# A hybrid decoder block on eight cores: padded state sums over 128 rows, paired score products at the diagonal, another phase order

## The chip, the cores and the metric

The kernel runs on the 8 cores of one Trainium2 chip, each with its own half of one of the four sequences. The metric is the device time in microseconds of the slowest core. The engines are TensorE (PE in the profile), VectorE (DVE), ScalarE (ACT), GpSimd (POOL) and SyncE (SP), which run side by side and wait for each other by semaphores.

## The reference, cut

A decoder block: forgetting attention and HGRN2 heads in one mixing layer, then cross attention over a memory, then a gated ConvFFN, each with a residual and a layer norm. The change is in the mixing layer alone.

```
logits = q k^T / sqrt(64) + c_q - c_k, causal, softmax, times v        # 8 heads of 64
# HGRN2, 4 heads of 128 x 128, chunks of 64 positions
cum    = cumsum(log_f) in the chunk
o      = (causal scores with decay) v + (q * exp(cum)) state
k_dec  = k * exp(cum_last - cum)
state  = exp(cum_last) * state + k_dec^T v                             # one sum per chunk
```

## The kernel before

The mixing stage goes over 16 tiles n: 4 passes p (two attention heads and one HGRN2 head each), and in each pass 4 tiles j of 1024 positions, of which a core owns the last 512 as queries. For each tile TensorE projects keys, values, forget gates, queries and output gates (phases `k`, `vi`, `f`, `q`, `qr`, `g`), and runs attention in ticks t: one tick is one block of 128 keys against up to 512 queries for two heads. Phase `S` (`pe_scores`) makes the score products, `E` their exponentials on ScalarE, `V` (`pe_values`) the product with the values. A tile has 8j+8 ticks, 320 in all; the last four of a tile are the diagonal ones.

A score product contracts over the 64 rows of a head: head 0 lies in rows 0 to 63, head 1 in rows 64 to 127, and the two matmuls (L688) go to two PSUM banks. Two ticks' `S` stand next to each other in the order. On a diagonal tick, 96-row matmuls with `sel` (L695) add the decays and a 128-row one (L696) adds the causal mask, right behind that tick's products.

For HGRN2, `kd` holds the decayed keys of the tile. `T` (`pe_keys_turned`) turns them in eight 128x128 blocks, `T_d` (`dve_keys_turned`, L1234) copies them to `kdT`. `st` and `st_o` (`pe_sums`, `pe_sums_odd`) are the sums of k_dec^T v: the first one (s=0) over seven chunks, 3 matmuls of 128 rows and one of 64 (L897), the other nine one matmul each over the 64 rows of its chunk (L901), even chunks in rows 0 to 63, odd ones in rows 64 to 127. The odd ones wait until the even ones of the same bank have ended. `st` with k=2 also makes the small halo product L914, which writes partitions 64 to 127, and `ho` (`pe_halo_out`, L928) uses those 64 rows. `sc` makes the scores within chunks, `st_d` chains the states on VectorE, `sb` casts them on GpSimd, `o` puts the output together.

The order of the phases on every engine is written out by hand: `TABLE` has a time for each phase of each tile, relative to its pass, `timetable` sorts them to one plan, and every engine goes through its own phases in that order (`go`). Phases other than `S` and `V` take turns in PSUM banks 6 and 7 (`take`), each waiting until its bank has been emptied; `S` takes turns in banks 0 to 3, each waiting for the exponential two ticks before. The second stage (`post`) begins when all engines have ended the first.

Of the kernel before, what the change touches and what calls it, by code (L numbers as in the profile page):

```python
# [32 lines left out]
C_TRI = 0  # L33
# [33 lines left out]
     ("ho_d",): 24.027, ("o_d",): 25.843, ("ot",): 29.197, ("ot_d",): 30.344, ("ss",): 30.629, ("ss_d",): 31.59, ("comb",): 33.938,  # L67
# [7 lines left out]
     ("turn",): 29.823, ("turn_d",): 30.348, ("vw", 2): 31.887, ("mids",): 32.053, ("vw", 3): 32.879, ("ktl",): 33.608,  # L75
     ("e_neg",): 33.992, ("sb", 0): 34.101, ("ends",): 35.276, ("qt",): 35.403, ("T",): 35.483, ("T_d",): 35.538, ("vw", 4): 35.835,
     ("e_pos",): 35.882, ("sc_d",): 35.901, ("sb", 1): 36.054, ("sc",): 36.378, ("st", 0): 41.39, ("st", 1): 41.407,
     ("st_o", 0): 41.498, ("st_o", 1): 42.075, ("st_d", 0): 42.837, ("st_d", 1): 42.992, ("sb", 2): 43.037, ("st", 2): 43.099,
     ("st_d", 2): 43.339, ("st_o", 2): 43.619, ("ho",): 45.049, ("o",): 45.634, ("ho_d",): 46.535, ("o_d",): 47.781,
     ("ss_d",): 48.489, ("lg",): 48.669, ("ss",): 48.681, ("mixed",): 48.95, ("ot",): 49.852, ("comb",): 51.065, ("ot_d",): 51.335,  # L80
# [7 lines left out]
     ("g",): 49.126, ("tails",): 49.856, ("tail_e",): 50.096, ("sb", 0): 50.788, ("g_d",): 51.104, ("T",): 51.116, ("ends",): 51.195,  # L88
     ("T_d",): 51.685, ("vw", 2): 52.128, ("turn",): 52.669, ("turn_d",): 53.069, ("sb", 1): 53.349, ("mids",): 53.468,
     ("st_d", 0): 53.839, ("ktl",): 54.729, ("st", 0): 54.938, ("st_o", 0): 55.026, ("e_neg",): 55.988, ("vw", 3): 56.726,  # L90
     ("e_pos",): 56.974, ("lg",): 57.181, ("qt",): 57.572, ("sb", 2): 57.801, ("st", 1): 58.501, ("st_d", 1): 59.087,
     ("st_o", 1): 59.28, ("vw", 4): 59.462, ("sc_d",): 59.679, ("sc",): 59.913, ("st", 2): 60.124, ("st_d", 2): 60.945,
     ("st_o", 2): 61.51, ("ho_d",): 62, ("ho",): 62.998, ("mixed",): 63.931, ("vw", 5): 64.997, ("o_d",): 65.188, ("o",): 65.926,
     ("hs",): 69.526, ("vw", 6): 69.58, ("ss",): 69.686, ("hs_o",): 69.812, ("ss_d",): 70.545, ("hs_d",): 70.627, ("comb",): 71.013,
     ("hx",): 71.168, ("hv",): 74.78, ("hv_d",): 75.8, ("eu",): 75.89, ("gain",): 77.423, ("ht_d",): 78.259, ("ht",): 78.882,
     ("ot",): 80.633, ("ot_d",): 80.646},
    {("vi", 0, 1): -31.109, ("vi", 0, 0): -30.164, ("vi_d", 0, 1): -29.908, ("vi_d", 0, 0): -28.809, ("k", 0): -28.432,
# [261 lines left out]
def build_program():  # L359
# [20 lines left out]
    with ExitStack() as es:  # L380
# [51 lines left out]
        def mix():  # L432
            with ExitStack() as es_m:
# [112 lines left out]
                def take(e, phase, drained, *event):  # L546
# [120 lines left out]
                def pe_scores(e, t):  # L667
# [9 lines left out]
                    if p == 0 and s == 8 * j + 4:  # L677
                        e.wait_ge(*t_sb.past(j))
                        if j == 0:
                            e.wait_ge(*sel_in.past())  # L680
# [1389 lines left out]
```

## Time and profile before

| | us |
|---|---|
| three runs | 1406.99, 1412.32, 1624.79; median 1412.32 |
| profiled execution | 1407.13; span of its slowest core 1405.6 |
| spans of its eight cores | 1393.7 to 1405.6 |
| granted TensorE clock of its cores | 0.982 to 0.988 |
| TensorE busy in the span | 1308.6 (93%) |
| VectorE | 936.9 (67%) |
| ScalarE | 842.0 (60%) |
| GpSimd | 335.3 (24%) |

The profile is one execution, read on core 7, the slowest. Times are counted from the first instruction. A busy TensorE isn't TensorE at its peak: matmuls overlap, and a matmul's time in a row (0.2 to 0.4 us) is much longer than the distance to the next one. How fast it goes is read from the distances of starts.

### The profile page before, as it was taken

The page shows a single profiled execution, that of the slowest core. Times are in us where ns is not written, and L with a number is a line of the kernel's source. Part 1 is how long each engine was busy: PE and PEld are TensorE (multiplying, and loading weights), DVE is VectorE, ACT ScalarE, POOL GpSimd, SP SyncE. Part 2 cuts the span into 40 slices and gives each one's busy share as a digit, 9 for nine tenths or more (in the row PEclk, how much of TensorE's full clock was granted, in tenths as well). Part 3 has the DMA queues.
Part 4 walks back from the last instruction along what each step waited for, and adds up shares of the span by engine and source line. Part 5 has one row for each costly group of instructions (what it writes and reads, how often), then busy time and mean ns, then how long its engine had stood idle before and what let it go on. Part 6 is the DMA issues. An engine that isn't in the chain of part 4 may idle for free.

```text
span 1405.6 us, 32943 instructions; the slowest of 8 cores (1393.7 to 1405.6 us)
## 1 busy us (share of the span) xinstructions
PE 1308.6 (93%) x10709; PEld 751.8 (53%) x10709; DVE 936.9 (67%) x1808; ACT 842.0 (60%) x1301; POOL 335.3 (24%) x372
## 2 busy tenths in 40 slices
PE   2899999999999999998499998999999999999997
PEld 1565656655655566555255554445555555554443
DVE  1677775776667756774288555988888888854434
ACT  0267776776677776887267654886666666641111
POOL 1212331322123321221111010005555444420000
PEclk9999999999999999998799999999999999999999
DMA  9742532632533313303466330334444221213343
GB/s 144 117 74 38 86 59 37 111 62 45 90 60 73 63 32 61 62 2 62 110 158 161 83 61 16 130 141 76 76 76 76 46 46 31 46 46 111 100 120 105
DMA packets 30963, 108.67 MB, mean 77 GB/s; under 512 B 3688, under 2 KB 4072, under 8 KB 25680
## 3 DMA queue, kind: packets, MB, share of 16 engines
q0 software_dynamic: 20704, 69.61, 30.1%
q1 hardware_dynamic: 10096, 36.95, 7.9%
q8 instruction: 94, 1.54, 0.4%
q14 instruction: 69, 0.57, 0.1%
HBM read 159.37 MB, written 16.78 MB: 125 GB/s over the span
## 4 chain that ended last, share of the span: by engine, by line
PE 47%; DMA 1%; issue 1%; ACT 1%; DVE 1%; DVEq 0%; POOL 0%; ACTq 0%; POOLq 0%
PE pp L1686 14%; PE pp L1636 12%; PE ps L1686 7%; PE ps L1636 6%; PE pp L1660 3%; DMA at_WU<-wslab 1%; PE ps L1646 1%; PE ps L1660 1%; PE pp L1588 1%; PE ps L1588 0%; PE pp L1603 0%; ACT at_junk L1748 0%; PE pp L1671 0%; DVE at_y L1878 0%; ACT at_xb L1760 0%
## 5 line engine op out<-in xcount | busy, mean ns | idle before, releaser
L976 ACT ACTIVATE sb_PT<-pp 128x1024 bf16<-128x1024 f32 x256 | 251.1, 1021 | 105.2 <-PE pp L688 104.5
L1686 PE MATMUL pp<-at_XT,at_WU 128*128 128x413 bf16 (+1 forms) x1168 | 210.9, 338 | 0.9 <-DVE at_TA L1959 0.9
L1577 POOL TENSOR_TENSOR at_H<-at_TG,at_TA 128x411 bf16<-128x411 f32 (+1 forms) x110 | 116.4, 1058 | 240.7 <-ACT at_TG L1835 240.6
L1686 PEld LDWEIGHTS pp<-at_XT,at_WU 128*128 128x128 bf16 x1168 | 113.8, 98 | 91.6 <-issue 1.3
L780 PE MATMUL ps<-sb_WA,at_xb 128*128 128x256 bf16 x1024 | 123.7, 275 | 1.9 <-DVE sb_oh L1285 0.5
L1959 DVE SCALAR_TENSOR_TENSOR at_TG<-pp,sb_pp,at_TG 128x411 f32<-128x411 f32 (+1 forms) x146 | 93.6, 641 | 34.0 <-ACT at_TG L1827 34.0
L721 PE MATMUL ps<-sb_Vw,sb_PT 128*128 128x65 bf16 x2048 | 103.7, 195 | 8.8 <-DVE sb_On L1348 5.9
L721 PEld LDWEIGHTS ps<-sb_Vw,sb_PT 128*128 128x128 bf16 x2048 | 85.8, 98 | 48.6 <-issue 30.5
L1686 PE MATMUL ps<-at_XT,at_WU 128*128 128x413 bf16 (+1 forms) x592 | 109.8, 338 | 0.0
L780 PEld LDWEIGHTS ps<-sb_WA,at_xb 128*128 128x128 bf16 x1024 | 97.3, 99 | 20.4 <-issue 7.4
L1636 PE MATMUL pp<-at_WD,at_H 128*128 128x512 bf16 x484 | 105.4, 379 | 0.0
L688 PE MATMUL pp<-sb_QT,sb_KT 64*128 64x512 bf16 (+3 forms) x640 | 103.3, 374 | 2.2 <-ACT sb_PT L976 1.7
L1959 DVE SCALAR_TENSOR_TENSOR at_TA<-pp,sb_pp,at_TA 128x411 f32<-128x411 f32 (+1 forms) x146 | 92.9, 636 | 5.4 <-ACT at_TA L1827 5.4
L1748 ACT ACTIVATE at_junk<-at_yo,at_st 128x1024 bf16<-128x1024 f32 x16 | 18.4, 1151 | 121.1 <-DVE at_st L1882 121.1
L638 POOL TENSOR_TENSOR sb_Sbf<-sb_Sal,sb_el 128x512 bf16<-128x512 f32 (+1 forms) x48 | 42.6, 896 | 196.9 <-DVE sb_Sal L1274 196.7
L1686 PEld LDWEIGHTS ps<-at_XT,at_WU 128*128 128x128 bf16 x592 | 57.7, 98 | 45.8
L1827 ACT ACTIVATE at_TG<-pp,sb_pp 128x411 f32<-128x411 f32 (+1 forms) x73 | 50.8, 696 | 48.4 <-PE pp L1686 48.4
L1512 POOL DMA_DIRECT2D at_WU<-wslab x76 | 41.5, 549 | 157.5 <-PE pp L1588 52.2
L1636 PEld LDWEIGHTS pp<-at_WD,at_H 128*128 128x128 bf16 x484 | 47.3, 98 | 57.1
L980 ACT ACTIVATE sb_PT<-pp,sb_Bk 128x512 bf16<-128x512 f32 (+3 forms) x128 | 57.9, 529 | 25.5 <-PE pp L696 25.4
L1748 ACT ACTIVATE at_junk<-at_y,at_st 128x1024 bf16<-128x1024 f32 (+1 forms) x34 | 39.1, 1151 | 40.9 <-DVE at_st L1882 40.8
L790 PE MATMUL ps<-at_xb,sb_WB 128*128 128x512 bf16 x256 | 61.4, 385 | 1.9 <-DMA sb_WB<-winB 0.8
(261 smaller groups left out, 2479.2 us busy)
## 6 DMA issues: line engine op xcount, KB each, us to landing
at_xb<-xP POOLq DMA_DIRECT2D x32, 1024.0 KB, 10.4
at_WU<-wslab POOLq DMA_DIRECT2D x76, 256.0 KB, 4.7
at_xin<-xn SPq DMA_DIRECT2D x16, 512.0 KB, 4.3
x2s<-at_X SPq DMA_DIRECT2D x16, 512.0 KB, 2.6
at_xo_in<-x2s SPq DMA_DIRECT2D x16, 512.0 KB, 5.3
out<-at_xo SPq DMA_DIRECT2D x15, 512.0 KB, 3.7
at_WD<-w_down POOLq DMA_DIRECT2D x22, 256.0 KB, 4.2
sb_WB<-winB POOLq DMA_DIRECT2D x4, 1024.0 KB, 17.4
```

The lines of the kernel that those rows point to most:

```text
L688: mm = e.matmul(ps[i[x]][:, 0:512 - off], KT[p % 2][r, 128 * kt:128 * kt + 128], QT[n % 2][r, off:512], start=True, stop=not diag)
L721: mm = e.matmul(ps[4 + x][:, 65 * q:65 * q + 65], PT[t % (NPT // 2)][:, x, 128 * q - off:128 * q - off + 128], v[:, x, :], start=(s == 0), ...
L780: mm = e.matmul(pt[:, 256 * t:256 * t + 256], x_of(n, k)[:, c, 256 * half + 128 * t:256 * half + 128 * t + 128], WA[p % 2][:, c, 128:384], ...
L790: mm = e.matmul(pt[:, :], WB[p % 2][:, c, 0:128], x_of(n, k)[:, c, :], start=(c == 0), stop=(c == NCH - 1))
L976: e.activation(out=P[:].rearrange("p x n -> p (x n)"), in_=pairs[t % 2][:], func=AF.Exp, scale=0.125).then_inc(*p_exp(t, 1))
L980: e.activation(out=P[:, x, 0:512 - off], in_=ps[2 * (t % 2) + x][:, 0:512 - off], func=AF.Exp, scale=0.125, bias=Bk[j][:, kt, 2 * p + x:2 ...
L1577: e.tensor_tensor(out=H[:, i, 411 * j:411 * j + m], in0=TG[k][:, 0:m], in1=TA[k][:, 0:m], op=ALU.mult).then_inc(*gated(i, j))
L1636: mm = e.matmul(ps[i][0:n, :], lhsT, wgt[:, c, half * 512:(half + 1) * 512], start=(c == 0), stop=(c == nk - 1))
L1660: mm = e.matmul(ps[i][:, 0:w], G[h][:, c, mt * 128:(mt + 1) * 128], XT[:, c, c0:c0 + w], start=(c == 0), stop=(c == NCH - 1))
L1686: mm = e.matmul(ps[k][:, 0:w], WU[n % 4][:, c, :], XT[:, c, 411 * j:411 * j + w], start=(c == 0), stop=(c == NCH - 1))
L1748: e.activation(out=junk[0:n, :], in_=yb[0:n, :], func=AF.Square, bias=s[0:n, 2:3], accum_out=s[0:n, 3:4]).then_inc(*stat("sq", ln, t))
L1959: e.scalar_tensor_tensor(out=buf[:, 0:m], in0=ps[ring.of.get(("u", i, j, br), 0)][:, c0:c0 + m], scalar=pp[:, cw:cw + 1], in1=buf[:, 0:m], ...
```

## The change

- `kdT` keeps the first three turned blocks. A new buffer `kdH` has two copies of the other five, the even one with zeros in rows 64 to 127, the odd one with zeros in rows 0 to 63. Every state sum contracts over 128 rows. `T_d` is three copies instead of one. `kdH` and 64 new columns of `ktl` are set to zero once at the start.
- The halo product L914 writes all 128 partitions, from 128 columns of `ktl`, of which the first 64 are zero; `sth` and L928 take all 128 rows.
- At a pair of diagonal ticks the products of both come first and then the decays and masks of both. Both ticks' waits for their banks come ahead of the first product.
- All times of `TABLE` are new. It has the same phases. 135 of 332 take the other one of banks 6 and 7.

```diff
-                ktl = M("ktl", [128, 576], BF16)
+                ktl = M("ktl", [128, 640], BF16)
-                kdT = M("kdT", [128, 8, 128], BF16)
+                kdT = M("kdT", [128, 3, 128], BF16)
+                kdH = M("kdH", [128, 2, 5, 128], BF16)
...
                 def pe_scores(e, t):
...
+                    diag = step(n, s)[2]
+                    if diag and t % 2:
+                        for u in (t - 1, t):
+                            pe_decays(e, u)
+                        return
...
+                    pe_products(e, t)
+                    if diag:
+                        pe_products(e, t + 1)
+
+                def pe_products(e, t):
...
                     for x in range(2):
                         i[x], before = sring.next(p_exp, *exp_of(t, x))
+                        sbank[t, x] = ps[i[x]]
                         if before:
                             e.wait_ge(*before[0].past(*before[1]))
...
+                def pe_decays(e, t):
...
+                    for x in range(2):
+                        h = 2 * p + x
+                        e.matmul(sbank[t, x][:, 0:512 - off], sel[:, 128 * h:128 * h + 128], F2[j][:, off:512], start=False, stop=False)
+                        e.matmul(sbank[t, x][:, 0:128], ident, cst[:, C_TRI:C_TRI + 128], start=False, stop=True).then_inc(*s_ps(t, x))
...
-                        mm = e.matmul(pt[:, 128 * t:128 * t + 128], ktl[:, 64 + 128 * t:192 + 128 * t], qt[:, 2 + 128 * t:130 + 128 * t])
+                        mm = e.matmul(pt[:, 128 * t:128 * t + 128], ktl[:, 128 + 128 * t:256 + 128 * t], qt[:, 2 + 128 * t:130 + 128 * t])
...
-                            r = slice(0, 128 if t < 3 else 64)
-                            mm = e.matmul(pt, kdT[r, t, :], v[r, t, :], start=(t == 0), stop=(t == 3))
+                            mm = e.matmul(pt, kdT[:, t, :] if t < 3 else kdH[:, 0, 0, :], v[:, t, :], start=(t == 0), stop=(t == 3))
...
-                        r = slice(64 * (c % 2), 64 * (c % 2) + 64)
-                        mm = e.matmul(pt, kdT[r, c // 2, :], v[r, c // 2, :])
+                        mm = e.matmul(pt, kdH[:, c % 2, c // 2 - 3, :], v[:, c // 2, :])
...
-                        mm = e.matmul(bank("st", n, 2)[64:128, 256:258], ktl[:, 0:64], qt[:, 0:2])
+                        mm = e.matmul(bank("st", n, 2)[:, 256:258], ktl[:, 0:128], qt[:, 0:2])
...
-                    e.matmul(pt[:, 260:262], vt[n % 2][64:128, 3, :], sth[64:128, :], start=True, stop=False)
+                    e.matmul(pt[:, 260:262], vt[n % 2][:, 3, :], sth[:], start=True, stop=False)
...
-                    e.tensor_copy(out=kdT[:].rearrange("p t n -> p (t n)"), in_=pb[bank_of["T", n]][:, :]).then_inc(*kdT_sb(n))
+                    turned = pb[bank_of["T", n]]
+                    e.tensor_copy(out=kdT[:].rearrange("p t n -> p (t n)"), in_=turned[:, 0:384])
+                    e.tensor_copy(out=kdH[0:64, 0].rearrange("p t n -> p (t n)"), in_=turned[0:64, 384:1024])
+                    e.tensor_copy(out=kdH[64:128, 1].rearrange("p t n -> p (t n)"), in_=turned[64:128, 384:1024]).then_inc(*kdT_sb(n))
...
+                    e.memset(kdH[:], 0.0)
+                    e.memset(ktl[:, 0:64], 0.0)
```

## Rows read from the trace of the kernel before

**Rows 1.** Windows: time, busy (instructions) PE, PEld, DVE, ACT, POOL, granted clock, DMA

```profile
13.00:60.00 47.00, 30.49 (x277) 18.70 (x278) 20.49 (x52) 8.71 (x14) 5.90 (x5) 0.98 0.84 133
60.00:630.00 570.00, 547.08 (x6045) 343.91 (x6043) 396.52 (x839) 401.25 (x536) 144.20 (x134) 0.99 0.36 61
630.00:645.00 15.00, 11.88 (x135) 7.06 (x133) 7.41 (x18) 11.39 (x16) 4.68 (x4) 0.77 0.73 141
645.00:683.00 38.00, 25.50 (x393) 16.92 (x391) 16.12 (x44) 24.86 (x36) 4.98 (x5) 0.87 0.01 2
```

**Rows 2.** Waits of all engines, 0 to 690: who for whom, us, times, longest

```profile
ACT sb_PT L976 <- PE pp L688: 104.5, 93, 3.8
...
ACT sb_PT L980 <- PE pp L696: 25.4, 20, 3.6
```

**Rows 3.** Waits of TensorE alone, 0 to 683, same columns

```profile
PE ps L734 <- DMA at_xb<-xP: 25.3, 2, 13.6
PE ps L721 <- DVE sb_On L1348: 5.9, 8, 1.9
...
PE pp L688 <- ACT sb_PT L976: 1.7, 6, 0.3
...
PE ps L897 <- DVE sb_kdT L1234: 0.9, 1, 0.9
```

**Rows 4.** TensorE's timeline, 304 to 315: start, us, what, shape, count

```profile
304.17 0.39 PE L688 MATMUL pp<-sb_QT,sb_KT 64*128 64x512 bf16 x1
304.23 0.22 PE L901 MATMUL ps<-sb_vt,sb_kdT 64*128 64x128 bf16 x1
...
311.63 0.41 PE L721 MATMUL ps<-sb_Vw,sb_PT 128*128 128x65 bf16 x8
311.97 0.61 PE L688 MATMUL pp<-sb_QT,sb_KT 64*128 64x512 bf16 x4
312.51 0.42 PE L721 MATMUL ps<-sb_Vw,sb_PT 128*128 128x65 bf16 x8
312.76 1.89 PE L799 MATMUL ps<-at_xb,sb_WB 128*128 128x512 bf16 x8
314.49 0.41 PE L721 MATMUL ps<-sb_Vw,sb_PT 128*128 128x65 bf16 x8
```

**Rows 5.** TensorE's timeline at a diagonal pair

```profile
318.85 0.22 PE L696 MATMUL pp<-sb_cst 128*128 128x128 bf16 x1
318.91 0.38 PE L695 MATMUL pp<-sb_F,sb_sel 96*128 96x512 bf16 x1
319.13 0.22 PE L696 MATMUL pp<-sb_cst 128*128 128x128 bf16 x1
319.28 0.34 PE L688 MATMUL pp<-sb_QT,sb_KT 64*128 64x384 bf16 x2
319.55 0.34 PE L695 MATMUL pp<-sb_F,sb_sel 96*128 96x384 bf16 x1
```

**Rows 6.** TensorE's timeline around the halo product, two places

```profile
62.07 0.19 PE L914 MATMUL ps<-sb_qt,sb_ktl 128*64 128x2 bf16 x1
62.41 0.21 PE L901 MATMUL ps<-sb_vt,sb_kdT 64*128 64x128 bf16 x1
...
317.62 0.19 PE L914 MATMUL ps<-sb_qt,sb_ktl 128*64 128x2 bf16 x1
317.75 0.42 PE L721 MATMUL ps<-sb_Vw,sb_PT 128*128 128x65 bf16 x8
```

**Rows 7.** TensorE's groups, 0 to 700: count, busy, mean ns, idle before, releaser

```profile
L901 PE MATMUL ps<-sb_vt,sb_kdT 64*128 64x128 bf16 x144 | 23.2, 219 | 4.4 <-DVE sb_stb L1253 1.2 <-DVE sb_Sal L1274 1.1
```

**Rows 8.** VectorE's groups, 0 to 690, same columns

```profile
L1234 DVE COPY sb_kdT<-ps 128x1024 bf16<-128x1024 bf16 x16 | 11.0, 688 | 3.8 <-PE ps L877 1.9 <-issue 1.7
...
L1354 DVE COPY sb_A<-ps 128x512 bf16<-128x512 bf16 x16 | 6.8, 422 | 4.6 <-PE ps L835 4.2
```

More of the change, by code:

```diff
@@ L97 @@
-    {("vi", 0, 1): -31.109, ("vi", 0, 0): -30.164, ("vi_d", 0, 1): -29.908, ("vi_d", 0, 0): -28.809, ("k", 0): -28.432,
-     ("k_d", 0): -28.147, ("g_d",): -26.517, ("g",): -25.761, ("vi_d", 1, 1): -25.638, ("f_d", 0): -24.409, ("vi", 1, 1): -23.68,
[4 rows of a table removed]
-     ("T_d",): -11.838, ("sb", 2): -11.531, ("ktl",): -10.629, ("e_neg",): -10.311, ("ends",): -9.848, ("st", 0): -9.475,
-     ("st_o", 0): -9.074, ("st_d", 0): -8.575, ("vw", 0): -8.077, ("sb", 1): -7.619, ("st", 1): -7.579, ("st_o", 1): -7.157,
-     ("st_d", 1): -6.226, ("e_pos",): -5.574, ("sc",): -4.509, ("qt",): -4.467, ("sc_d",): -4.075, ("lg",): -3.806,
-     ("load_p",): 0.031, ("st", 2): 2.727, ("st_o", 2): 2.743, ("st_d", 2): 3.028, ("ho",): 3.079, ("ho_d",): 3.747, ("o",): 4.165,
-     ("o_d",): 4.613, ("mixed",): 6.835, ("ot",): 9.741, ("ot_d",): 10.742, ("ss",): 10.802, ("ss_d",): 11.291, ("comb",): 13.87,
-     ("eu",): 17.703, ("gain",): 18.746},
@@ L145 @@
-    {("vi", 0, 1): -31.525, ("vi_d", 0, 1): -30.925, ("vi", 0, 0): -30.136, ("vi_d", 0, 0): -30.032, ("k_d", 0): -28.844,
-     ("k", 0): -28.239, ("g",): -25.881, ("g_d",): -24.548, ("vi", 1, 1): -23.377, ("f", 0): -23.245, ("f", 1): -22.979,
-     ("vi_d", 1, 1): -22.456, ("f_d", 0): -22.203, ("f_d", 1): -21.791, ("q_d",): -20.433, ("s1",): -20.367, ("kf",): -19.757,
[3 rows of a table removed]
-     ("st_o", 0): -10.258, ("ends",): -9.889, ("e_neg",): -9.758, ("mids",): -9.305, ("hp_d",): -9.253, ("st", 1): -8.935,
-     ("st_o", 1): -8.502, ("T_d",): -8.269, ("e_pos",): -7.775, ("st_d", 0): -7.292, ("st_d", 1): -6.934, ("ktl",): -6.455,
-     ("vw", 0): -6.004, ("qt",): -5.431, ("sc",): -4.352, ("sc_d",): -4.307, ("sb", 1): -2.478, ("sb", 0): -1.759, ("sb", 2): -0.476,
-     ("lg",): -0.034, ("st", 2): 1.065, ("st_o", 2): 2.792, ("ho",): 3.034, ("st_d", 2): 3.594, ("ho_d",): 3.709, ("o",): 4.635,
-     ("o_d",): 5.066, ("ot",): 9.779, ("ot_d",): 11.816, ("ss",): 12.374, ("comb",): 13.754, ("ss_d",): 13.886, ("mixed",): 17.23,
-     ("eu",): 17.409, ("gain",): 19.667},
@@ L180 @@
-    {("mh",): 26.203, ("vi", 0, 1): 28.488, ("vi", 0, 0): 29.073, ("f", 0): 29.564, ("vi_d", 0, 1): 29.759, ("vi_d", 0, 0): 29.825,
-     ("f_d", 0): 30.228, ("qr",): 31.636, ("qr_d",): 32.171, ("f", 1): 33.225, ("f_d", 1): 34.467, ("vi_d", 1, 1): 35.185,
-     ("vi", 1, 1): 35.321, ("k", 1): 35.946, ("s1",): 36.015, ("k", 0): 36.119, ("s2",): 36.441, ("k_d", 1): 36.962, ("s3",): 37.157,
-     ("s4",): 37.161, ("k_d", 0): 37.253, ("g",): 37.546, ("sum",): 37.579, ("kf",): 37.764, ("g_d",): 37.904, ("tails",): 38.122,
-     ("mids",): 38.218, ("vw", 0): 38.42, ("q_d",): 39.23, ("kd",): 39.808, ("vi_d", 1, 0): 40.226, ("q",): 40.61,
-     ("tail_e",): 41.398, ("vi", 1, 0): 41.601, ("ktl",): 41.658, ("e_pos",): 41.991, ("ends",): 43.37, ("e_neg",): 43.842,
[6 rows of a table removed]
-     ("comb",): 71.696, ("eu",): 77.012, ("gain",): 78.784, ("ot",): 80.905, ("ot_d",): 83.069},
@@ new lines @@
+    {("vi", 0, 1): 28.729, ("vi_d", 0, 1): 29.479, ("vi_d", 0, 0): 29.582, ("f_d", 0): 29.641, ("vi", 0, 0): 29.787,
[4 rows of a table added]
+     ("vi", 1, 0): 41.449, ("vw", 0): 41.709, ("mids",): 42.139, ("q_d",): 42.152, ("vi_d", 1, 0): 42.486, ("e_neg",): 43.595,
+     ("ktl",): 43.626, ("T",): 43.915, ("st", 0): 44.658, ("T_d",): 45.037, ("e_pos",): 45.104, ("st_o", 0): 45.763,
+     ("ends",): 46.118, ("qt",): 47.305, ("mh",): 47.747, ("st_d", 0): 47.747, ("sc",): 47.969, ("sc_d",): 48.384, ("st", 1): 49.021,
+     ("st_o", 1): 49.187, ("st_d", 1): 49.685, ("sb", 2): 49.883, ("st", 2): 51.389, ("lg",): 51.393, ("vw", 1): 51.94,
+     ("st_o", 2): 52.163, ("st_d", 2): 52.542, ("ho_d",): 53.706, ("ho",): 54.448, ("vw", 2): 54.675, ("o_d",): 56.494,
+     ("vw", 3): 56.831, ("o",): 58.925, ("hs_d",): 59.553, ("vw", 4): 60.793, ("hs",): 61.115, ("hs_o",): 61.823, ("hv",): 63.375,
+     ("hx",): 63.859, ("ss",): 64.238, ("ss_d",): 65.763, ("hv_d",): 66.458, ("vw", 5): 66.474, ("ht",): 68.485, ("comb",): 69.029,
+     ("eu",): 69.508, ("ht_d",): 71.332, ("vw", 6): 71.516, ("mixed",): 71.976, ("gain",): 75.312, ("ot_d",): 80.905,
+     ("ot",): 80.989},
@@ new lines @@
+    {("vi", 0, 1): -31.988, ("vi_d", 0, 1): -30.639, ("vi", 0, 0): -29.544, ("k", 0): -28.684, ("vi_d", 0, 0): -28.283,
+     ("k_d", 0): -27.69, ("g",): -25.714, ("g_d",): -25.475, ("load_p",): -25.29, ("vi_d", 1, 1): -24.714, ("vi", 1, 1): -24.552,
[4 rows of a table added]
+     ("mids",): -10.163, ("st_o", 0): -10.042, ("k_d", 1): -9.945, ("e_pos",): -8.518, ("hp_d",): -8.302, ("T_d",): -8.189,
+     ("e_neg",): -7.99, ("st", 1): -7.86, ("st_d", 0): -7.755, ("st_o", 1): -7.481, ("st_d", 1): -7.438, ("sb", 0): -6.678,
+     ("vw", 0): -6.025, ("ktl",): -6.021, ("qt",): -5.516, ("lg",): -4.513, ("sc",): -4.179, ("sc_d",): -2.467, ("sb", 1): -0.207,
+     ("st", 2): 1.335, ("st_d", 2): 2.799, ("sb", 2): 2.97, ("st_o", 2): 3.064, ("ho",): 4.034, ("o",): 4.832, ("ho_d",): 5.098,
+     ("o_d",): 6.244, ("ot",): 10.242, ("ot_d",): 11.845, ("ss",): 12.525, ("ss_d",): 13.882, ("mixed",): 14.956, ("comb",): 15.771,
+     ("eu",): 17.749, ("gain",): 18.689},
@@ new lines @@
+    {("k", 0): -14.097, ("vi", 0, 0): -10.877, ("k_d", 0): -9.867, ("vi_d", 0, 0): -7.897, ("vi", 0, 1): -7.407, ("f", 0): -5.488,
+     ("vi_d", 0, 1): -5.171, ("f_d", 0): -4.923, ("qr",): -4.071, ("vw", 0): -2.884, ("vi", 1, 1): -2.879, ("qr_d",): -2.271,
+     ("q",): -1.484, ("vi_d", 1, 1): -1.264, ("q_d",): -0.441, ("g",): -0.211, ("g_d",): 0.813, ("f", 1): 1.302, ("f_d", 1): 2.642,
+     ("k", 1): 3.848, ("s1",): 3.973, ("s2",): 4.28, ("k_d", 1): 4.697, ("vw", 1): 5.547, ("s3",): 5.825, ("s4",): 5.891,
+     ("vi", 1, 0): 6.121, ("sum",): 7.924, ("vi_d", 1, 0): 8.09, ("kf",): 8.994, ("tails",): 9.978, ("mids",): 11.211,
[3 rows of a table added]
+     ("st_o", 2): 20.261, ("st_d", 1): 20.487, ("st_d", 2): 20.581, ("st_o", 1): 20.654, ("ho",): 21.347, ("ho_d",): 21.489,
+     ("sb", 2): 22.774, ("o",): 24.554, ("o_d",): 25.661, ("ss",): 25.771, ("lg",): 25.79, ("ss_d",): 26.637, ("comb",): 28.227,
+     ("gain",): 35.349, ("eu",): 36.208, ("mixed",): 36.212, ("ot_d",): 36.367, ("ot",): 36.755},
[4 rows of a table added]
+     ("k", 1): 24.068, ("k_d", 1): 25.448, ("kd",): 25.794, ("sum",): 25.913, ("qr",): 26.699, ("tails",): 27.849, ("qr_d",): 28.014,
+     ("mids",): 28.239, ("vw", 2): 28.347, ("tail_e",): 29.323, ("e_neg",): 29.66, ("ktl",): 30.095, ("e_pos",): 30.143,
[3 rows of a table added]
+     ("st", 2): 42.207, ("st_o", 2): 42.877, ("ho_d",): 43.205, ("ho",): 43.409, ("o",): 44.359, ("o_d",): 46.184, ("ss_d",): 47.422,
+     ("mixed",): 48.04, ("ss",): 48.222, ("ot_d",): 49.979, ("ot",): 50.57, ("comb",): 50.958, ("eu",): 53.703, ("gain",): 53.77},
@@ new lines @@
+    {("mh",): 18.104, ("vi", 0, 1): 27.277, ("vi", 0, 0): 28.357, ("vi_d", 0, 1): 28.982, ("f", 0): 29.825, ("vi_d", 0, 0): 29.946,
+     ("f_d", 0): 30.287, ("qr_d",): 31.138, ("qr",): 31.644, ("f_d", 1): 33.723, ("f", 1): 34.279, ("vi_d", 1, 1): 35.289,
[3 rows of a table added]
+     ("vi", 1, 0): 41.505, ("tail_e",): 41.884, ("ktl",): 42.269, ("ends",): 43.563, ("T",): 43.823, ("e_neg",): 43.978,
[4 rows of a table added]
+     ("hs",): 59.812, ("hs_d",): 60.518, ("hs_o",): 61.4, ("vw", 4): 61.467, ("ss",): 62.52, ("ss_d",): 64.061, ("hv_d",): 64.497,
+     ("mixed",): 64.501, ("hv",): 65.365, ("ht_d",): 65.578, ("hx",): 65.699, ("vw", 5): 65.866, ("ht",): 66.84, ("vw", 6): 69.111,
+     ("comb",): 73.899, ("eu",): 75.382, ("gain",): 79.945, ("ot",): 81.361, ("ot_d",): 81.736},
[5 rows of a table added]
+     ("k_d", 1): -15.243, ("tail_e",): -14.181, ("k", 1): -14.119, ("ends",): -13.421, ("mids",): -13.384, ("T_d",): -12.453,
+     ("T",): -11.738, ("ktl",): -11.268, ("e_neg",): -10.791, ("hp_d",): -10.771, ("e_pos",): -10.468, ("qt",): -10.117,
[3 rows of a table added]
+     ("o_d",): 7.588, ("ot",): 12.357, ("ss",): 13.894, ("ss_d",): 14.689, ("ot_d",): 15.314, ("comb",): 19.152, ("mixed",): 20.102,
+     ("gain",): 21.417, ("eu",): 21.694},
@@ L554, in mix @@
                 seen = set()
+                sbank = {}
                 def once(e, signal, *event):
@@ L676, in pe_scores @@
                         e.wait_ge(*proj.past("k", n, 1))
[L677 to L680, printed above, removed]
+                    pe_products(e, t)
+                    if diag:
+                        pe_products(e, t + 1)
+                def pe_products(e, t):
+                    n, s = STEPS[t]
+                    p, j = n // 4, n % 4
+                    kt, off, diag = step(n, s)
                     i = [0, 0]
@@ L691, in pe_scores @@
                             mm.then_inc(*s_ps(t, x))
-                    if diag:
-                        for x in range(2):
-                            h = 2 * p + x
-                            e.matmul(ps[i[x]][:, 0:512 - off], sel[:, 128 * h:128 * h + 128], F2[j][:, off:512], start=False, stop=False)
-                            e.matmul(ps[i[x]][:, 0:128], ident, cst[:, C_TRI:C_TRI + 128], start=False, stop=True).then_inc(*s_ps(t, x))
+                def pe_decays(e, t):
+                    n, s = STEPS[t]
+                    p, j = n // 4, n % 4
+                    off = step(n, s)[1]
+                    if p == 0 and s == 8 * j + 4:
+                        e.wait_ge(*t_sb.past(j))
+                        if j == 0:
+                            e.wait_ge(*sel_in.past())
+                    for x in range(2):
+                        h = 2 * p + x
+                        e.matmul(sbank[t, x][:, 0:512 - off], sel[:, 128 * h:128 * h + 128], F2[j][:, off:512], start=False, stop=False)
+                        e.matmul(sbank[t, x][:, 0:128], ident, cst[:, C_TRI:C_TRI + 128], start=False, stop=True).then_inc(*s_ps(t, x))
                 def pe_values(e, t):
@@ L1225, in dve_ktl @@
                     e.wait_ge(*kfac.past(n))
-                    e.tensor_tensor(out=ktl[:], in0=R1[:, 448:1024], in1=En[:], op=ALU.mult).then_inc(*ktld(n))
+                    e.tensor_tensor(out=ktl[:, 64:640], in0=R1[:, 448:1024], in1=En[:], op=ALU.mult).then_inc(*ktld(n))
                 def dve_keys_turned(e, n):
@@ L1278, in dve_states @@
                             e.wait_ge(*ho_ps.past(n - 1))
-                        e.tensor_tensor(out=sth[64:128, :], in0=bank("st", n, 2)[64:128, 256:258], in1=cst[64:128, C_HH:C_HH + 2],
+                        e.tensor_tensor(out=sth[:], in0=bank("st", n, 2)[:, 256:258], in1=cst[:, C_HH:C_HH + 2],
                                         op=ALU.mult).then_inc(*hsd(n))
```

159 lines of the change are left out of this document (69 added, 90 removed), and 175 rows, old and new, of the table TABLE.

## The prediction

> **What bounds the kernel now.** I read the windows by stage first [rows 1]. From 60 to 630 us TensorE is busy 547 of 570 us, VectorE 397 and ScalarE 401. The opening (13 to 60) and the tail of the mixing stage (630 to 683) are not full: 30 of 47, then 37 of 53. From 683 on is the second stage, which the diff leaves alone. So between 60 and 630 an engine's time counts fully only on TensorE. The waits say the same from the other side [rows 2]: ScalarE stood 104.5 and 25.4 us waiting for score products, while TensorE stood only 1.7 us before the products for ScalarE, and 5.9 us for the longest of its other waits, the one for x (25.3) aside [rows 3].
>
> But a busy TensorE isn't one at its peak, so the next view is its timeline [rows 4]. The reader should look at starts. Eight value products (L721, 65 columns) are followed 0.25 us later by a projection (312.51 to 312.76), but 0.34 us later by score products of 64 rows (311.63 to 311.97): 0.09 more. The four score products run as two pairs side by side, so two times 512 columns; a projection's eight such matmuls start 0.216 us apart (1.73 us from 312.76 to 314.49 over 8). That makes 0.43 us, yet the next 128-row matmul comes 0.54 us later (311.97 to 312.51): 0.11 more. Going into and out of the 64-row form costs 0.20 us, 0.10 us for each switch. The 96-row matmuls (L695) are no switch: L696 to L695 takes 0.06 us, what 128 columns need (318.85 to 318.91) [rows 5].
>
> At a diagonal pair the kernel goes in, out, in, out: from L696 to the second tick's products is 0.15 us instead of 0.06 (319.13 to 319.28), and from two products of 384 columns, side by side, to L695 0.27 instead of 0.16 (319.28 to 319.55) [rows 5]. The halo sum L914 writes 64 partitions and switches too: its 2 columns hold the next matmul back by 0.13 (317.62 to 317.75) [rows 6].
>
> **The change part by part.** I went along TensorE's order as each timetable sorts it and counted changes between 128 (or 96), 64, 8 rows and the 64-partition output. Before: 502. After: 332, of which 160 visits to the 64-row form, 320 switches, are the score pairs themselves and can't go. Of the 170 that go, 64 are the second entry and exit at the 32 diagonal pairs; some 106 are of the state sums and halo products, seven phases for each of 16 tiles, of which about half were already beside score products. With the old order and the new matmuls it would be 330, so the redrawn order takes nothing more here. Price: 170 x 0.10 = 17.0 us less.
>
> *Padding.* A 128-row matmul of 128 columns issues in 0.06 us (318.85 to 318.91 [rows 5]), and a 64-row one can't take less than its columns, so the padded rows as such are free. But a 64-row sum can run beside a 64-row score product: the one at 304.17, of 512 columns, is followed by a sum 0.06 later, not 0.22 [rows 4]. The order has some 50 such neighbourhoods, 0.056 each: 2.8 us lost. Were all 160 sums (144 at L901 [rows 7], 16 at L897 by the code) hidden so today, it would be 9.0; were none, 0. The Trainium skill (TensorE: Matmul & The Clock Gate, Part 3) puts the gain of small-row matmuls in their running side by side, and so speaks against padding; the sum by it would be the 9.0 bound.
>
> *Order of even and odd sums.* `st_o` still waits for the end of `st`. Where they stand next to each other TensorE waits: 0.34 us from L914 to L901 (62.07 to 62.41) against 0.13 to a value product [rows 6], so 0.2 to 0.3. In the old order 16 of 48 pairs have under 0.3 us of other work between, in the new one 29. Weighted by how much is missing: 2 us lost. Bounds 0 and 13 x 0.3 = 3.9.
>
> *VectorE.* The copy of the turned keys was one of 128x1024, 0.688 us [rows 8]. Now it is 384, 640 and 640 columns. 128x512 of the same type takes 0.422 [rows 8], so a column costs 0.52 ns and an instruction 0.156: 0.36 + 0.49 + 0.49 = 1.33 us, 0.64 more, x16 = 10.3 us of VectorE. It has room (397 of 570), so it isn't a bound. It is on the path from `T` to `st` though: the new order leaves 0.5 us of other matmuls there at n=7 and 1.6 to 1.7 at n=0, 11 and 15, where 1.33 plus the end of `T` is needed; the others have 2.4 to 11.5. About 1.2 us at n=7, little at the three, and what queues behind on VectorE (the casts that free banks 6 and 7 for the next projection): 2 us lost. Bounds 0 and 10.3. The key product `ktl` keeps its 576 columns; `sth` goes from 64 to 128 partitions, of which the shape of the instruction (2 columns) shows no cost; the two memsets, 1280 and 64 columns, are about 1.0 us by the same price and lie before 13.6 us, until when x is awaited [rows 3]; without that cover they'd cost this 1.0.
>
> *Both ticks' products first.* Now the first tick's bias matmuls wait for the banks of the second too, thus for ScalarE's exponentials of two ticks ago. ScalarE is in order and works on those anyway; behind the stall stands all of TensorE, and ScalarE then waits up to 0.4 us for its first bias matmul. TensorE waited 1.7 us in six times for such a bank [rows 3]. Taken at 0, bounds 0 and 32 x 0.3 = 9.6 were it to wait each time.
>
> *Order.* The phases are the same 1041 on TensorE; 11 move five places or more, most in the last tile (`sc`, `ho`, `st`). On ScalarE it is mostly `lg`, on VectorE `vw` and `comb`. On POOL `mh` 3 passes `kf` and `kd` of tile 14, and `load_w` passes one `sb`; `load_p` 2 and 3 move by 7 and 4 places. POOL was busy 144 of 570 us [rows 1], so a load a few places later is hidden by the time that x lies ready; without that it could cost what the opening shows for x, up to 13.6 us [rows 3]. These loads bring the weights of a whole pass and are issued long before it. Taken at 0, bounds 6 us either way: TensorE's longest sum of waits for VectorE at one line in [rows 3] is of that size. The clock belongs here: between 630 and 645, where TensorE has waits, 0.77 was granted, so part of it ran at the 1.2 GHz level and 15 x 0.23 = 3.5 us of clock is missing; from 645 to 683 it was 0.87 [rows 1]. One more stretch like the first is 3.5 us.
>
> *Where the cover ends.* About 28 of the 170 switches lie in the opening and the tail, where TensorE waits for others: half of these are no gain, 1.5 us.
>
> Sum: -17.0 + 2.8 + 2.0 + 2.0 + 1.5 = -8.7 us. The profiled execution took 1407.1 (span 1405.6 and 1.5 around it), so 1398.4; I say 1398. The median of the three runs shown is 1412.3 and their fastest 1407.0; against the median the same sum would end near 1403, which is in the range.
>
> **The rivals.**
> A, likeliest (0.58): TensorE stays the bound and gives back half of what the switches cost: 1392 to 1404.
> B, more (0.22): the redrawn order also closes small waits, and the copies stay hidden. Then -17 + 2.8 - 6 = -20, 1387. For it: the waits for VectorE are many and small, and the order is free to close them. Against: VectorE gets 10 us more.
> C, nothing (0.12): the switches were cover for VectorE and ScalarE, and TensorE now waits where it drained. 1407. For it: both are at 70% from 60 to 630 [rows 1]. Against: it is ScalarE that waits (130 us [rows 2]).
> D, slower (0.08): the longer copy lands on the path of each tile. The place is `T` to `st`; it decides once less than 1.5 us of other matmuls is between them and VectorE comes late to it by a queue of its own. 10.3 us for the copies, 3.9 for adjacent sums, 9 for all overlap lost, and two more stretches like that of 630 to 645 (7 us), less 17: +13, 1420. Against: in the trace TensorE waited 0.9 us for that copy in all [rows 3].
> The skill's rule against padding gives +9.0 in place of 2.8: 1404.6, inside A and C; chance 0.1, held within them.
>
> **How the numbers follow.** The range 1386 to 1410 holds A, C and two thirds of B: it leaves D and the fast end of B, under 0.2. Faster by over 2%, about what a measurement of this kernel can tell from no change, would be under 1384: 0.05 out of B. Slower by over 2% would be over 1440: 0.02 out of D. The rest, 0.93, is within.
>
> **What would show it.** In the profile after: L721 to L688 and back still costs 0.20 us; the sums are 128*128 and 0.056 apart with no gap before them; a diagonal pair has one entry, so L696 is followed by L695 of the next tick in 0.06; three copies of 0.36, 0.49, 0.49; the mixing stage ends near 674 instead of 683, the second stage keeps its 723 us. I am wrong if 64-row products still stand alone beside padded sums with new gaps before L897 or the sums, if waits for the copy grow past 5 us, or if the second stage moves by more than 3.

## The result and the profile after

The changed kernel takes 0.9962 of the time of the kernel before, with a 95% interval of 0.9953 to 0.9971: 5.4 us less of some 1410 (medians 1404.24 against 1409.89 over 15 runs each). Now and then either kernel runs with the cores of a die at a lower granted clock (one changed run took 1602.60 us, at 0.81 to 0.83), and every ratio here compares only the runs without that. The gain forecast was 8.7 us, so it came, but too small. Of the 5.8 us between the 1398.4 of the forecast's sum and 1404.24, 3.1 are gain that did not come, and 2.8 are its starting point: the profiled execution of before, 1407.1, was faster than the median. The profiled execution of the changed kernel took 1403.46 us; its slowest core is now core 5.

First the windows by stage, core 5 of the changed kernel, columns as in [rows 1], and its longest stretch on core 7:

```profile
13.00:60.00 47.00, 30.35 (x274) 18.61 (x275) 20.07 (x50) 8.72 (x14) 4.56 (x3) 1.00 0.69 113
60.00:630.00 570.00, 540.93 (x6086) 346.23 (x6084) 405.62 (x874) 403.27 (x541) 144.06 (x140) 0.99 0.42 64
630.00:645.00 15.00, 11.86 (x128) 7.27 (x128) 7.04 (x17) 11.87 (x14) 1.08 (x1) 0.66 0.68 125
645.00:683.00 38.00, 25.71 (x374) 15.84 (x371) 15.91 (x43) 21.95 (x33) 7.74 (x10) 0.83 0.05 17
...
60.00:630.00 570.00, 540.03 (x6101) 345.67 (x6098) 407.64 (x883) 405.72 (x545) 145.22 (x139) 0.99 0.39 65
```

[rows 1] are of core 7, so core 7 is the one to compare. In the same 570 us its TensorE does more matmuls (6101 against 6045) and is busy 7 us less; VectorE is busy 11 us more. So work moved forward, but not by all that the switches gave. The stage's last matmul (the squares of the halo outputs, L952, now L969) starts at 670.6 us as a mean over the eight cores, at 674.3 before. From there to the end it is 725.2 us, before 724.8. So all of the gain of these two executions, 3.7 us, is in the mixing stage, as forecast, and what is missing is missing there.

TensorE's timeline, changed kernel, two places, with [rows 5] and [rows 6] beside it:

```profile
310.65 0.41 PE L740 MATMUL ps<-sb_Vw,sb_PT 128*128 128x65 bf16 x8
310.99 0.60 PE L699 MATMUL pp<-sb_QT,sb_KT 64*128 64x512 bf16 x4
311.53 1.92 PE L799 MATMUL ps<-sb_WA,at_xb 128*128 128x256 bf16 x16
313.29 0.22 PE L918 MATMUL ps<-sb_vt,sb_kdH 128*128 128x128 bf16 x1
313.34 0.17 PE L931 MATMUL ps<-sb_qt,sb_ktl 128*128 128x2 bf16 x1
313.66 0.22 PE L918 MATMUL ps<-sb_vt,sb_kdH 128*128 128x128 bf16 x1 [0.15 <-PE ps L931]
313.79 0.65 PE L740 MATMUL ps<-sb_Vw,sb_PT 128*128 128x65 bf16 x16
314.37 0.55 PE L699 MATMUL pp<-sb_QT,sb_KT 64*128 64x512 bf16 x4
314.85 0.39 PE L714 MATMUL pp<-sb_F,sb_sel 96*128 96x512 bf16 x1
...
315.36 0.22 PE L715 MATMUL pp<-sb_cst 128*128 128x128 bf16 x1
315.42 0.33 PE L714 MATMUL pp<-sb_F,sb_sel 96*128 96x384 bf16 x1
```

A visit to the 64-row form still costs 0.34 and 0.54, as in [rows 4]. The diagonal pair has one visit (314.37 to 314.85); from the first tick's mask to the second tick's decays is 0.06 us (315.36 to 315.42), where [rows 5] had 0.15 and 0.27. The halo product L931 is 0.05 behind the sum ahead of it. But the odd sum behind L931 comes 0.32 us later (313.34 to 313.66), about as late as the 0.34 of [rows 6], and the profile names what it waits for: TensorE itself, at L931. The wait that stood beside the switch is there without it.

The Trainium skill (TensorEngine Tiling, Key Properties) says that changing the tiling mode drains TensorE. By it a padded product should follow a 128-row matmul with no gap, and the trace agrees: L931 starts 0.05 us behind the sum.

VectorE's groups after, columns as in [rows 8]:

```profile
L1254 DVE COPY sb_kdH<-ps 64x640 bf16<-64x640 bf16 x16 | 7.9, 494 | 0.2
L1253 DVE COPY sb_kdH<-ps 64x640 bf16<-64x640 bf16 x16 | 7.5, 472 | 0.0
...
L1252 DVE COPY sb_kdT<-ps 128x384 bf16<-128x384 bf16 x16 | 5.7, 356 | 9.0 <-PE ps L896 8.2 <-issue 0.6
```

0.356 + 0.472 + 0.494 = 1.32 us against the 1.33 forecast and the 0.688 of [rows 8]. The work was priced right.

**Where the time went.** For each matmul of the mixing stage I took the distance of its end to the end of the one before. Between matmuls of one form the median distance in the trace of before is 216 ns for 512 columns, 56 for 128 and 25 for 8, and that much of each distance is the matmul itself. An entry to the 64-row form adds 103 ns and an exit 106, again as medians. So up to 104 ns of the rest went to a switch where the form changes, and what was left to a wait (over 250 ns), to small rests, or to stretches at 1.2 GHz. Means of the eight cores of one profiled execution each, in us:

| kernel | switches | overlap of 64-row matmuls | waits over 250 ns | at 1.2 GHz | stage in all |
|---|---|---|---|---|---|
| before | 50.0 | -63.2 | 52.9 | 13.2 | 661.0 |
| changed | 33.1 | -61.8 | 62.0 | 15.9 | 657.3 |
| pair_only | 43.6 | -63.1 | 54.2 | 12.4 | 656.6 |
| pad_only | 39.5 | -62.3 | 64.3 | 13.4 | 661.9 |
| new_order_only | 55.5 | -62.7 | 50.7 | 15.7 | 666.0 |
| new_order_pair | 48.7 | -62.5 | 50.2 | 18.0 | 662.1 |
| one_copy_nowait | 33.3 | -62.0 | 57.9 | 11.2 | 646.7 |

The switches gave 16.9 us. The overlap took 1.4 back, waits 9.1 and slow clock 2.7; that leaves 3.7, the change of this stage in these two executions. As a switch is capped at 104 ns in this account, its column is close to a count times a price; it bears out the count of 170, and the medians bear out the price. What made the waits is the question of the experiments.

### The profile page after: what moved, and what is told of

The parts are those of the page before. It is cut to its first block, busy times and chain, and to the rows that moved or that the text cites. A ratio compares the mean times of both kernels' runs of the same rounds, so it can differ in the third digit from the quotient of the medians.

```text
span 1401.8 us, 32977 instructions; the slowest of 8 cores (1388.7 to 1401.8 us)
## 1 busy us (share of the span) xinstructions
PE 1299.7 (93%) x10709; PEld 752.3 (54%) x10709; DVE 945.8 (67%) x1842; ACT 841.5 (60%) x1301; POOL 330.2 (24%) x372
## 4 chain that ended last, share of the span: by engine, by line
PE 47%; DMA 1%; issue 1%; ACT 1%; DVE 1%; DVEq 0%; POOL 0%; ACTq 0%; POOLq 0%
PE pp L1708 14%; PE pp L1658 12%; PE ps L1708 7%; PE ps L1658 6%; PE pp L1682 3%; DMA at_WU<-wslab 1%; PE ps L1668 1%; PE ps L1682 1%; PE pp L1610 1%; PE ps L1610 0%; ACT at_junk L1770 0%; PE pp L1625 0%; PE pp L1693 0%; DVE at_y L1900 0%; ACT at_xb L1782 0%
## 5 line engine op out<-in xcount | busy, mean ns | idle before, releaser
L699 PE MATMUL pp<-sb_QT,sb_KT 64*128 64x512 bf16 (+3 forms) x640 | 98.0, 372 | 3.2 <-ACT sb_PT L993 1.9
L997 ACT ACTIVATE sb_PT<-pp,sb_Bk 128x512 bf16<-128x512 f32 (+3 forms) x128 | 57.9, 531 | 27.1 <-PE pp L715 27.0
L809 PE MATMUL ps<-at_xb,sb_WB 128*128 128x512 bf16 x256 | 61.8, 386 | 2.7 <-DMA sb_WB<-winB 2.3
```

The lines of the kernel that those rows point to most:

```text
L699: mm = e.matmul(ps[i[x]][:, 0:512 - off], KT[p % 2][r, 128 * kt:128 * kt + 128], QT[n % 2][r, off:512], start=True, stop=not diag)
L809: mm = e.matmul(pt[:, :], WB[p % 2][:, c, 0:128], x_of(n, k)[:, c, :], start=(c == 0), stop=(c == NCH - 1))
L997: e.activation(out=P[:, x, 0:512 - off], in_=ps[2 * (t % 2) + x][:, 0:512 - off], func=AF.Exp, scale=0.125, bias=Bk[j][:, kt, 2 * p + x:2 ...
```

## The experiments

A kernel's ratio is its median time over that of the kernel before, timed beside it. Its 95% interval stands in brackets; the difference of two such ratios is good to some 2 us.

**One part at a time, in the old order and in the new.** Four kernels. pair_only is the kernel before with the new `pe_scores`:

```diff
-                    if diag:
-                        for x in range(2):
-                            e.matmul(... sel ...); e.matmul(... ident ...)
+                    if diag and t % 2:
+                        for u in (t - 1, t):
+                            pe_decays(e, u)
+                        return
+                    pe_products(e, t)
+                    if diag:
+                        pe_products(e, t + 1)
```

> The kernel before with one edit, both diagonal ticks' products first, in the old order. It takes 64 of the 502 switches away: 6.4 us less, ratio 0.9955, and the count of 64-row entries falls by 32. If the rival is right that the double wait for banks gives it back (TensorE then stands before the second tick's products for ScalarE), the wait for the exponential grows by some 5 us and the ratio is 0.999 to 1.000.

Measured: 0.9973 (0.9961 to 0.9984), 3.8 us less. The 6.4 us of switches are there (50.0 to 43.6), but 2.6 us came back. By the same account TensorE's delays over 60 ns before a score product rose from 5.0 us in 21 places to 7.4 us in 35, and 2.0 of these 2.4 us stand before a product that follows another one, inside a visit. That is the double wait for the banks; the other waits hardly moved. (By the code, the second tick's waits stand behind the first tick's products and ahead of its bias matmuls, not ahead of the first product, as the list of the change has it.) Neither case as written: the wait is real and costs less than half of the gain.

pad_only has the padded buffers, three copies, 128-row sums and wider halo products of the diff, and nothing else:

```diff
-                        r = slice(64 * (c % 2), 64 * (c % 2) + 64)
-                        mm = e.matmul(pt, kdT[r, c // 2, :], v[r, c // 2, :])
+                        mm = e.matmul(pt, kdH[:, c % 2, c // 2 - 3, :], v[:, c // 2, :])
```

> The kernel before with padded sums, padded halo products and three copies instead of one, in the old order and with the old diagonal ticks. Some 106 switches less (10.6 us), 1.4 to 2.8 us of overlap lost. Theory 1, the longer copies and VectorE's 10 us are what gives the gain back: ratio 0.998 to 1.001. Theory 2, they are hidden and it is the redrawn order that costs: 0.994 to 0.996.

Measured: 1.0010 (0.9999 to 1.0022). In the old order padding is worth nothing: 10.5 us of switches gone, 11.4 us of waits come, and neither reordering nor pairing is in it. So the waits are made by padding or by what comes with it. (old_order, below, against pair_only says the same with pairing in both: 0.9986 and 0.9973.)

old_order is the changed kernel with the old `TABLE`:

> The changed kernel with the table of the kernel before. 330 switches, as few as with the new table (332). Theory 1 (copies on VectorE's queue): as the changed kernel or slower, ratio 0.996 to 0.999, waits over 0.25 us on TensorE at 60 us or more. Theory 2 (the new order adds the waits): 0.991 to 0.993, those waits near the 53 us of before.

Measured: 0.9986 (0.9972 to 1.0000), waits of 66.1 us. The redrawn order isn't what holds the gain down: it is worth 3.4 us of the 5.4.

new_order_only is the kernel before with the new `TABLE`:

> The kernel before with nothing but the new table. By its order 558 switches instead of 502: 5.6 us more from these. Theory 2 (the new order also adds waits): ratio 1.007 to 1.010. Theory 1 (the new order closes waits, at the price of switches that no longer exist after the change): 1.000 to 1.003.

Measured: 1.0024 (1.0014 to 1.0035), 3.4 us more. Its switches cost 55.5 us (5.5 more, where 56 more were counted in the order), and its waits 2.2 less. The new order puts sums where they fit best once they are no switches: it costs without the padding and pays with it.

**What in the padding makes the waits.** one_copy takes the two half copies away. The padding is left out with them: the sums take in the neighbouring chunk.

```diff
-                    e.tensor_copy(out=kdT..., in_=turned[:, 0:384])
-                    e.tensor_copy(out=kdH[0:64, 0]..., in_=turned[0:64, 384:1024])
-                    e.tensor_copy(out=kdH[64:128, 1]..., in_=turned[64:128, 384:1024])
+                    e.tensor_copy(out=kdT..., in_=turned[:, :])
```

> The changed kernel with one copy of 128x1024 of the turned keys, as before the change; the sums take all 128 rows of it, so that the neighbouring chunk is added in (part of the computation changed: the zero padding is left out). Theory 1, the 0.64 us more of VectorE time per tile is what gives the gain back: some 8 to 10 us less than the changed kernel, ratio to before 0.989 to 0.991, waits over 0.25 us on TensorE back near 53 us. Rival, the waits come from something else in the padding (the even and odd sums one after the other, the wider halo product): 0.995 to 0.996, as the changed kernel.

Measured: 0.9928 (0.9915 to 0.9940). Against the changed kernel that is 4.8 us for 10.2 us of VectorE's time. Theory 1 holds in kind, but not for all of what is missing: half of the 8 to 10 us expected. Against new_order_pair (below), which has the same order and the same one copy but 64-row sums, one_copy is 9.6 us faster where 15.6 us of switches are gone.

one_copy_behind adds a memset of 0.658 us (the profile's mean of 16) behind the copy and its signal:

```diff
+                    if n:
+                        e.wait_ge(*idle_d.past(n - 1))
+                    e.memset(scratch[:], 0.0).then_inc(*idle_d(n))
```

> one_copy with a memset of 0.6 us on VectorE right behind the copy and its signal, so the state sums get their keys as early as in one_copy but all that is behind on VectorE comes as late as in the changed kernel. The padding is left out as in one_copy. If the copies cost through VectorE's queue: as the changed kernel, 0.995 to 0.997. If they cost on the path from the turned keys to the sums: as one_copy, 0.989 to 0.991.

Measured: 0.9946 (0.9931 to 0.9961), 2.5 us above one_copy and 2.3 below the changed kernel. It is between the two, and the intervals overlap on both sides: VectorE's queue is perhaps half of it, the other half this run doesn't tell. Its profiled execution was the fastest of its six (1399.09, median 1401.93), so its trace doesn't show the cost either. The signal of the last copy also frees the bank of `T` for the next phase; here it comes as early as in one_copy, and no run takes that apart from the rest.

no_even_wait is the changed kernel without one line in `pe_sums_odd`. All sums now use all rows, and TensorE makes them in program order.

```diff
                 def pe_sums_odd(e, n, k):
-                    e.wait_ge(*st_ps.past("e", n, k))
```

> The changed kernel without the wait of the odd sums for the even ones, which 128-row matmuls in program order don't need. Its 29 adjacent groups cost 0.2 to 0.3 us each by the prediction, and 48 in all wait for one semaphore: 4 to 6 us less than the changed kernel, ratio to before 0.992 to 0.993. Rival, that these waits only stand in for later ones on the same chain (VectorE's states): 0.996.

Measured: 0.9924 (0.9910 to 0.9938), 10.7 us less than before and 5.4 less than the changed kernel. TensorE's timeline of this kernel (core 1), at the place shown above for the changed one:

```profile
313.21 0.22 PE L918 MATMUL ps<-sb_vt,sb_kdH 128*128 128x128 bf16 x1
313.26 0.17 PE L931 MATMUL ps<-sb_qt,sb_ktl 128*128 128x2 bf16 x1
313.29 0.22 PE L918 MATMUL ps<-sb_vt,sb_kdH 128*128 128x128 bf16 x1
313.35 0.65 PE L740 MATMUL ps<-sb_Vw,sb_PT 128*128 128x65 bf16 x16
```

The odd sum starts 0.03 us behind L931, not 0.32. The delays over 60 ns before all sums fall from 11.8 us in 37 places to 5.9 in 14, so the time and the trace agree on what the line costs.

act_half_nowait is no_even_wait with one of the half copies on ScalarE, behind VectorE's first copy:

```diff
+                def act_keys_turned(e, n):
+                    ...
+                    e.wait_ge(*kdT_sb.past("a", n))
+                    e.activation(out=kdH[64:128, 1]..., in_=turned[64:128, 384:1024], func=AF.Copy).then_inc(*kdA_sb(n))
```

> The changed kernel with the odd half of the turned keys copied by ScalarE beside VectorE's even half, and without the wait of no_even_wait. VectorE's three copies are two (0.85 us instead of 1.33), 7.8 us less on VectorE, 16 x 0.7 us more on ScalarE. Theory 1: 5 us less on top of no_even_wait, ratio to before 0.988 to 0.990. Rival, ScalarE waiting in order for VectorE's first copy holds up the exponentials: 0.995 or slower.

Measured: 0.9997 (0.9988 to 1.0006), 10.3 us worse than no_even_wait. The rival is right. TensorE's waits in this kernel (core 3), columns as in [rows 3], and below them the first two lines' own in no_even_wait (core 1):

```profile
PE ps L744 <- ACT sb_PT L997: 5.5, 10, 1.7
PE pp L703 <- ACT sb_PT L997: 5.5, 13, 1.1
...
PE ps L919 <- ACT sb_kdH L1056: 1.4, 1, 1.4
...
PE ps L908 <- ACT sb_kdH L1056: 1.1, 1, 1.1
...
PE ps L740 <- ACT sb_PT L992: 3.0, 6, 1.2
PE pp L699 <- ACT sb_PT L992: 2.9, 9, 0.7
```

The waits for the exponentials before the values and before the score products were 3.0 and 2.9 us and are 5.5 each here; those for ScalarE's copy are new. Over the eight cores, TensorE's delays that end with an exponential go from 12.7 to 17.2 us and those that end with this copy from 0 to 3.9, which is 8.4 of the 10.3. ScalarE has idle time, but its copy waits for VectorE's first one, and the exponentials behind it come later.

**Whether the two costs add up.** one_copy_nowait has both edits, one copy and no wait; the padding is left out as in one_copy.

> The changed kernel with both suspected costs out: one copy of the turned keys, so that the zero padding is left out as in one_copy, and no wait of the odd sums for the even ones. one_copy took 4.8 us and no_even_wait 5.4 us off the changed kernel. If the two are independent terms: 10 us, ratio to before 0.989. If both only bring the same sums forward: 0.992, no better than either.

Measured: 0.9891 (0.9874 to 0.9908), 15.4 us less than before and 10.0 less than the changed kernel, where the two single runs add up to 10.2: as far as these runs tell, they are independent terms. That 15.4 is near the switches' 16.9 less the overlap's 1.4 doesn't show that the whole of the switches comes through. The even wait stood in the kernel before as well, so taking it out is a gain beside that of the switches, and something else took about as much away. The table shows it: waits are 57.9 us here, 50.2 in new_order_pair, though neither the copies nor the even wait is in them. Two lines of TensorE's waits (core 1) show where part of it stands:

```profile
PE ps L739 <- ACT sb_PT L991: 5.3, 8, 1.9
...
PE pp L698 <- ACT sb_PT L991: 2.7, 8, 0.7
```

Over the eight cores, the delays over 60 ns that end with an exponential are 7.3 us before, 9.7 in new_order_pair, 11.8 in the changed kernel and 14.9 here. It looks as if TensorE, losing less elsewhere, comes to ScalarE's exponentials too early more often; no run was made to show that alone.

split_signal is no_even_wait where the even sums wait for the first two copies alone:

```diff
-                    e.tensor_copy(out=kdH[0:64, 0]..., in_=turned[0:64, 384:1024])
+                    e.tensor_copy(out=kdH[0:64, 0]..., in_=turned[0:64, 384:1024]).then_inc(*kdT_sb("even", n))
...
-                        e.wait_ge(*kdT_sb.past(n))
+                        e.wait_ge(*kdT_sb.past("even", n))
```

> no_even_wait, and the even sums wait for the first two copies alone (0.85 us), the odd ones for the third. VectorE's work is that of the changed kernel. The path from the turned keys to the first sum is 0.49 us shorter in each of 16 tiles. If the copies cost on that path: 1.5 to 3 us less than no_even_wait, ratio to before 0.990 to 0.991; if through VectorE's queue alone: 0.992, as no_even_wait.

Measured: 0.9923 (0.9907 to 0.9939), the same as no_even_wait to within some 2 us. 0.49 us less on the path to the first sum, 16 times, is worth nothing that can be seen; the upper half of the expected 1.5 to 3 us is out, its lower end isn't. The bank of `T` is freed as late as before here.

old_order_nowait is old_order without the wait.

> old_order without the wait of the odd sums for the even ones. If that wait is what holds padding down in the old order too: 4 to 6 us less than old_order, 0.994 to 0.996. If the old order suffers from the copies and its places for the sums instead: 0.997 to 0.999.

Measured: 0.9941 (0.9925 to 0.9957), 6.3 us less than old_order. The wait costs about as much in either order.

new_order_pair is the kernel before with the new table and the paired products, but 64-row sums.

> The kernel before with the new table and both ticks' products first, but with 64-row sums and one copy. From new_order_only (+3.4 us) and pair_only (-3.8 us) it should be at 0.999 to 1.000. What the changed kernel (0.996) is below it is what the padding is worth in the new order: 4 to 6 us, against a loss of 1.4 in the old one. Were padding worth nothing in either order, this kernel would be at 0.996.

Measured: 0.9996 (0.9984 to 1.0008). The parts add up as expected. In the new order padding is worth 4.8 us (0.9996 to 0.9962), in the old one it costs 1.4, hardly clear of nothing. By the table it takes 15.6 us of switches away in the new order and brings 11.8 us of waits.

## Why the prediction was right and where it was wrong

**The step that failed** is the sizing of what the change puts on the other side: the term for VectorE's longer copies, 2.0 us in the sum and 4.8 measured, and the term for both ticks' products first, taken at 0 and 2.6 measured. The switches themselves were priced right.

**What bounds the kernel: right in the main.** TensorE stays the bound, and of 170 switches taken from it some of the time comes through. But it is not a bound without slack: padded kernels have more waits even with the copies and the even wait gone (57.9 us in one_copy_nowait, 50.2 in new_order_pair). That is what rival C's mechanism would do, in part: the switches had been cover for waits.

**The switches: right.** 170 of them at 0.10 us, 17.0 forecast, 16.9 in the table. 64 of them at the diagonal, 6.4 forecast and 6.4 in the table for pair_only.

**Padding: right in kind.** The lost overlap is 1.4 us, not 2.8; that is 25 neighbourhoods at 0.056, where the forecast took 50. The rule of the Trainium skill (TensorE: Matmul & The Clock Gate, Part 3) that small-row matmuls gain by running side by side bears on little here: 1.4 us of the 9.0 that it could have cost.

**VectorE: the term that was mis-sized most.** "2 us lost", within bounds of 0 and 10.3. one_copy puts it at 4.8. The step reasoned mainly from the path from `T` to `st` and looked for places where too little work lies between; split_signal takes 0.49 us off the way to the first sum of each tile and gains nothing that can be seen. "It has room, so it isn't a bound" was true of VectorE's share of busy time and said nothing of its order: each phase behind the copies comes 0.64 us later. one_copy_behind puts perhaps half of the cost on that queue. Which later phase pays is open, and so is the other half; that the bank of `T` is freed later is a rival that no run tests.

**Both ticks' products first: wrong.** "Taken at 0", because TensorE had waited only 1.7 us for such banks. pair_only shows 2.6 us. A likely reason, which no run shows by itself: the products of the second tick now stand ahead of four bias matmuls that used to cover the wait, and the 1.7 us of [rows 3] holds only gaps that the profile sees as idle time, while a wait shorter than a matmul's own tail doesn't show there.

**Even and odd sums.** The forecast priced only what more adjacency would add (2.0 us). The delays over 60 ns that end with TensorE's own signal are 3.7 us before and 5.0 after, so 1.3 came; all delays before sums went from 12.7 to 11.8. But the whole wait, 5.4 us, could have gone with the change, and I took it for a part of the kernel. Before the change it kept apart sums in different rows that write one bank; no run leaves it out there. The forecast's rivals had no case in which the change leaves a wait that it has made needless.

**The order: right that it takes no switches more, wrong to take it at 0.** It is worth 3.4 us with the padding: in the old order both edits give 2.0 us, and the waits are 66.1 us there against 62.0.

**The clock.** 2.7 us more at 1.2 GHz, forecast as 0 with a bound of a few us. It varies from 11.2 to 18.0 us between these kernels with no order that I can name, so I don't put it down to an edit.

The account of the forecast: -16.9 + 1.4 + 4.8 + 2.6 + 2.7 = -5.4, where it had -17.0 + 2.8 + 2.0 + 0 + 0, + 2.0 for adjacent sums and + 1.5 for the ends of the stage. That this meets the measured 5.4 is luck. The terms come from different runs, those of 4.8 and 2.6 are good to some 2 us each, the clock's is of two single executions, and the 3.4 us that the order is worth are not in it. With them it is -8.8, and some 3 us of loss stays without a run of its own. The table says the same by another way: padding brings 11.8 us of waits in the new order, and the copies are less than half of that. The extra waits for the exponentials are part of the rest; what the others wait for is not taken apart here.

Of the rivals, A comes nearest: TensorE stays the bound and gives back some of what the switches cost, though two thirds and not half, and 1404.24 lies just past its 1404. C's mechanism accounts for part of the loss at most, as said. D did not decide: TensorE waited for the copies themselves 1.4 us in all on core 5, and the second stage kept its time.

A version that beats both kernels: no_even_wait, one line less, 0.9924.

## What to carry to other kernels

Count mode switches of TensorE in its program order and price one from the starts around a single visit: that term held here. Then ask of each wait in the edited code what it was for, and take out those whose reason went with the change; here the one line left behind cost as much as the change gained. Work added to an engine at 70% isn't free when its phases are handed over in a fixed order: here it cost about half of its time, far more than the few places where a path looked tight. And not all of the time taken from the engine that bounds a kernel need come through: here its waits for the others grew as its own work shrank.

## What the runs showed of the hardware

A matmul that waits for a semaphore set by the matmul just before it on TensorE starts 0.32 us behind it (L931 to L918 in the changed kernel), and 0.03 us behind it with the wait away. I had expected 0.2 to 0.3, and not that 16 tiles of it come to 5.4 us. Of 96-row matmuls the traces show that they are no switch beside 128-row ones: the median distance is 2 ns longer, against 103 to 106 ns at an entry to or an exit from the 64-row form. A copy of 640 columns takes VectorE 0.47 to 0.49 us on 64 partitions, what the 128-partition copies of [rows 8] give for as many columns: half the partitions are no cheaper.
